# The first top-16 search of a layer's retrieval, behind the last chunk's residual instead of in front of it

## The chip, the cores and the metric

The kernel runs on one core of one Trainium2 chip. The metric is the device time of one execution in microseconds (us). Three runs of the kernel before took 3815.0, 3826.67 and 3836.09 us; the median is 3826.67 us.

## The reference

A decoder trunk of two layers over 512 tokens of width 1024, all float32. Each layer has a token mixer (stick-breaking attention with 8 heads, differential attention with 4, gates, an output projection) and then a channel mixer, each with an RMSNorm ahead of it and a conditioned gate and a residual add behind it. Around the change stands the seam between the two:

```
x = x + gate1 * y                                   # y: merged @ w_out
h = rmsnorm(x, norm2_g) * (1 + scale2) + shift2
q = h @ wq                                          # 8 heads, 2 halves of 128
scores = q . subkeys                                # 128 keys per half
s_top, i_top = top_k(scores, 16)                    # per half
best, pos = top_k(s_top[0] + s_top[1], 16)          # of the 256 sums
expert_idx = i_top[0] * 128 + i_top[1]  at pos
a = sum_d h * u[expert_idx];  act = gelu(a) * softmax(best)
y = sum_e act * v[expert_idx]
```

u and v are tables of 16384 rows of 4 KB for each layer. Each token picks 16 rows for each of 8 heads.

## The kernel before, in words

The 512 tokens are four chunks of 128. In the channel mixer chunks 0 and 1 are done sparsely: for each head and chunk ("unit", 16 of them, numbered j) VectorE (DVE) searches the best 16 keys (`topk(l, j)`), GpSimd (POOL) fetches the picked rows of u and later of v by indirect DMAs (L1218, one for each of the 16 picks, 128 rows of 4 KB, so 512 KB each) into a ring of 8 buffers, and DVE multiplies each with the token's h (L1478, for u) or adds it to a running sum (L1484, for v, into `peer_sum`). Chunks 2 and 3 are done densely: TensorE (PE) transposes all 128 tiles of u (L571) and multiplies them (L581), a gate map is made from the picks (L612), and all of v is multiplied (L628, L639). SyncE (SP) streams the tiles of u and v and the query weights by plain DMAs of 512 and 576 KB.

Every engine runs one program in a written order and meets the others at semaphores. The order that matters here:

- DVE, in front of the channel mixer: `residual(c)` for each chunk waits for the output projection of the chunk (PE, L516), adds it to x in two halves (L1653, L1655), waits for ScalarE (ACT) to sum the squares (L904), finishes the root (L1271 to L1278) and writes the normed chunk h2 (L1289, L1291). PE transposes h2 (L508), ACT copies that to hT (L910).
- The scores of unit 0 are made early, from chunk 0 alone (L526, L533), and ACT copies them to `sc0` (L932).
- PE: all of `out_rows`, then the transposes of chunks 2 and 3, then, when hT is whole, for each head: query (L548), scores (L558), and some of the tiles of the dense part.
- POOL: waits for `topk_done` of unit 0, issues the 16 gathers of its u rows; a gather n waits until row n-8 has been used. Then the u rows of unit 1, the v rows of unit 0, and so on.
- DVE, in the channel mixer (`channel_mix`): rows 0 to 9 of the gathered rows, `topk_dense(head 0, chunk 2)` which waits for the scores of head 0 (`sc_ev`), `topk(l, 1)`, rows 10 to 19, `topk_dense(head 0, chunk 3)`, and so on through the heads, ten rows between two searches. Behind the heads come rows up to 160, then `gate_maps` (one column step, L1493 and L1498, one gate step, L1509, and one or two rows for each of 32 batches), more rows, `kept_maps` (waits for ACT's and so PE's progress in the second half of the dense part, L1530), and rows to the end. `add_to_x` ends the layer.
- SP, at the same place: the first four tiles of u once the output projection is done (L461), the spill of x for chunk 3 (L462), then the query weights of head 1 (L464, two DMAs, each once the scores of head 0 are done), then tiles of u as PE frees them.
- ACT, in the heads: copies of the queries and scores, copies of the turned tiles (L1032), and at heads 2, 4 and 6 and at tile 60 one exponential for the gates of the dense part (`gates_t`, L977), which waits for DVE's searches of the heads before.

The one-hot buffer of the search (`A_ONEHOT`, columns 32512 to 33023) lies in the same memory as the end of h2's chunk 3 (columns 32000 to 33023), which is written by `residual(3)` and read by PE's transposes of chunk 3.

Of the kernel before, what the change touches and what calls it, by code (L numbers as in the profile page):

```python
# [33 lines left out]
CH = SEQ // P  # L34
# [81 lines left out]
def build(nc, io, out):  # L116
    with ExitStack() as ctx:
# [88 lines left out]
        peer_sum = mod[:, 0:GCH, :]  # L206
# [1025 lines left out]
        def _(dve):  # L1232
            def park():
                dve.sem_inc(S["parked_dve"], 1)
# [32 lines left out]
            def inv_root_mean(dst, start, total, n):  # L1267

                width = dst.shape[-1]
                a, b = newton[:, 0, 0:width], newton[:, 1, 0:width]  # L1270
                dve.tensor_scalar(a, total, 1.0 / n, EPS, ALU.mult, ALU.add)  # L1271
                dve.tensor_tensor(b, start, start, ALU.mult)
                dve.drain()
                dve.tensor_tensor(a, a, b, ALU.mult)
                dve.drain()
                dve.tensor_scalar(a, a, -0.5, 1.5, ALU.mult, ALU.add)
                dve.drain()
                dve.tensor_tensor(dst, start, a, ALU.mult)  # L1278
                dve.drain()

            def norm_gain(l, which):
                gain = mod[:, GAIN2 if which else GAIN1, :]
                dve.wait_ge(S["g_in"], 32 * l + 16 * which + 16)
                dve.wait_ge(S["mod_evac"], l * MOD_BLOCKS + (MOD_BLOCKS if which else 0) + FIRST_BLOCKS)
                dve.scalar_tensor_tensor(gain, gain, 1.0, g_row[:, :], ALU.add, ALU.mult).then_inc(S["norm_gain"], 1)

            def norm_rows(ch, which, h):
                shift, gain = (mod[:, SHIFT2, :], mod[:, GAIN2, :]) if which else (mod[:, SHIFT1, :], mod[:, GAIN1, :])
                dve.scalar_tensor_tensor(h[:, ch, :], x[:, ch, :], rstd[:, ch:ch + 1], gain, ALU.mult, ALU.mult)  # L1289
                dve.drain()  # L1290
                dve.tensor_tensor(h[:, ch, :], h[:, ch, :], shift, ALU.add).then_inc(S["norm_h"], 1)  # L1291
# [131 lines left out]
            def topk(l, j):  # L1423

                par = j % 2
                top_keys(sc0 if j == 0 else gsc[:, par, j // 2, :, :])
                top_sums(best[:, par, :])
                split_picks()
                read_picks(sel_f)
                pick_rows(l, j)  # L1430
# [105 lines left out]
            def channel_mix(l):  # L1536

                dve.wait_ge(S["tr_done"], 4 * CH * l + 4 * CH)
                park()
                for hd in range(HEADS - 1):  # L1540
                    rows(l, 20 * hd, 20 * hd + 10)
                    topk_dense(l, hd, 0)
                    if hd == 0:
                        topk(l, 1)
                    rows(l, 20 * hd + 10, 20 * hd + 20)
                    topk_dense(l, hd, 1)
                    if hd % 2 == 0 and hd > 0:
                        gates_dense(l, hd // 2 - 1)
                topk_dense(l, HEADS - 1, 0)
                topk_dense(l, HEADS - 1, 1)  # L1550
                rows(l, 20 * (HEADS - 1), 20 * (HEADS - 1) + 8)
                gates_dense(l, BLOCKS - 1).then_inc(S["pre_done"], 1)
                rows(l, 20 * (HEADS - 1) + 8, G_ROW)
                dve.wait_ge(S["pq_ev"], ND * l + ND)
                park()
                gate_maps(l)
                rows(l, G_END, KEEP0)
                kept_maps(l, 0, KEEP0)
                rows(l, KEEP0 + NB, KEEP1)
                kept_maps(l, 1, KEEP1)  # L1560
                rows(l, KEEP1 + NB, UNITS * ROWS)

            def next_norm(l, ch):

                if l < DEPTH:
                    if ch == 0:
                        norm_gain(l, 0)
                        dve.wait_ge(S["st_used"], TILES * (l - 1) + HALF + 32 + STREAM) if l > 0 else None
                    dve.wait_ge(S["sq_done"], CH * l + ch + 1)
                    inv_root_mean(rstd[:, ch:ch + 1], root0[:, ch:ch + 1], ss[:, ch:ch + 1], D)  # L1570
                    norm_rows(ch, 0, h1)
                else:
                    if ch == 0:
                        dve.wait_ge(S["g_in"], 32 * DEPTH + 16)
                    dve.wait_ge(S["out_sq"], ch + 1)
                    inv_root_mean(rstd[:, ch:ch + 1], root0[:, ch:ch + 1], ss[:, ch:ch + 1], D)
                    dve.scalar_tensor_tensor(h2[:, ch, :], x[:, ch, :], rstd[:, ch:ch + 1], g_row[:, :],
                                             ALU.mult, ALU.mult).then_inc(S["out_ready"], 1)
# [39 lines left out]
            for l in range(DEPTH):  # L1618
                if l == 0:
                    for ch in range(CH):  # L1620
                        next_norm(0, ch)
                dve.memset(bias0, 0.0).then_inc(S["zeros_done"], 1)
                dve.wait_ge(S["small_in"], 48 * l + 48)
                for c in range(2):
                    dve.tensor_tensor(lam_prod[:, c, :], lam_raw[:, 2 * c, :], lam_raw[:, 2 * c + 1, :], ALU.mult)
                dve.drain()
                dve.tensor_reduce(lam_sum[:, :], lam_prod[:, :, :], AX.X, ALU.add).then_inc(S["lam_summed"], 1)
                dve.tensor_scalar(g_sub[:, :], g_sub[:, :], lam_rest[:, bass.ds(l, 1)], None, ALU.mult)
                dve.wait_ge(S["lam_exped"], l + 1)
                dve.tensor_tensor(neg_lam[:, :], lam_exp[:, 1:2], lam_exp[:, 0:1], ALU.subtract)  # L1630
                dve.drain()
                dve.tensor_tensor(neg_lam[:, :], neg_lam[:, :], lam_init[:, bass.ds(l, 1)], ALU.subtract)
                with dve.Fori(0, TURNS) as t:
                    mix(l * TURNS + t, t)
                with dve.Fori(0, MT // 2) as m2:
                    for s in range(2):
                        m = l * MT + m2 * 2 + s
                        for b in range(2):
                            dve.wait_ge(S["sig_done"], 2 * m + b + 1)
                            dve.wait_ge(m_mm[s], 4 * (l * (MT // 2) + m2) + b + 7)  # L1640
                            dve.tensor_tensor(sig[:, s, b, :], sig[:, s, b, :], ps[:, 4 * s + 2 + b, :], ALU.mult)  # L1641
                        dve.drain()
                        dve.tensor_tensor(merged[:, bass.ds(m2 * 2 + s, 1), :].rearrange("p a n -> p (a n)"),
                                          sig[:, s, 0, :], sig[:, s, 1, :], ALU.add).then_inc(S["merged_done"], 1)
                dve.drain()
                norm_gain(l, 1)
                dve.drain()

                def residual(c):
                    for n in range(2):  # L1650
                        cols = slice(n * 512, (n + 1) * 512)
                        dve.wait_ge(S["wo_done"], 2 * CH * l + 2 * c + n + 1)
                        dve.tensor_tensor(out_tmp, ps[:, OUT_BANK[c] + n, :], mod[:, GATE1, cols], ALU.mult)  # L1653
                        dve.drain()
                        dve.tensor_tensor(x[:, c, cols], x[:, c, cols], out_tmp, ALU.add).then_inc(S["x_upd"], 1)  # L1655
                        dve.drain()
                    dve.wait_ge(S["sq2_done"], CH * l + c + 1)
                    inv_root_mean(rstd[:, c:c + 1], root0[:, c:c + 1], ss[:, c:c + 1], D)
                    norm_rows(c, 1, h2)

                for c in range(CH - 1):
                    residual(c)
                dve.wait_ge(S["sc0_ev"], 2 * l + 2)
                park()
                topk(l, 0)
                residual(CH - 1)
                dve.drain()
                dve.memset(peer_sum, 0.0)
                channel_mix(l)
                add_to_x(l)  # L1670
                dve.drain().then_inc(S["layer_done"], 1)
# [73 lines left out]
```

## Time and profile before

| | |
|---|---|
| median of three runs | 3826.67 us |
| run of the profiled execution | 3836.09 us |
| its span, from the first to the last instruction | 3825.2 us |
| busy: PE / DVE / POOL / ACT | 92% / 69% / 35% / 26% |
| mean granted clock of PE | 0.958 |
| DMA, mean over the span | 261 GB/s |

The run of 3836.09 us is the one to which a span of 3825.2 us belongs by size; 10.9 us lie around the span. Busy shares are averages over stages with different limits, so what a change is worth is read in the stage that it touches.

### The profile page before, as it was taken

Reading aid. Unit: us, or ns where it says so; the run is one execution under the profiler, and the core shown is the slowest. Engines: PE = TensorE matmul, PEld = TensorE weight load, DVE = VectorE, ACT = ScalarE, POOL = GpSimd, SP = SyncE. Lnnn points to the kernel's source line nnn. Section 1 sums busy time; section 2 is a strip of 40 time slices with the busy share of each in tenths; the row PEclk is TensorE's granted clock in tenths of the full one; section 3 lists DMA queues with packets and bytes.
Section 4 is the critical chain, followed back from the end, with each engine's and each line's share of the span. In section 5 each row is a group of like instructions: output and inputs, shape, how many; then the busy total and the mean of one; then the engine's idle time right before and its main releaser. Section 6 shows DMA issues by size and latency. Waiting matters only on the chain.

```text
span 3825.2 us, 46586 instructions
## 1 busy us (share of the span) xinstructions
PE 3500.0 (92%) x13798; PEld 2243.5 (59%) x13798; DVE 2627.4 (69%) x5631; ACT 993.2 (26%) x2169; POOL 1352.9 (35%) x1220
## 2 busy tenths in 40 slices
PE   6998998999858998999988889989997699999998
PEld 4555445777755457884445554457766544688643
DVE  5656016898898678676576640279898977687766
ACT  2333012323354002330023330123333620133200
POOL 0000002554323656566500000044443246666652
PEclk8999999999978999999989989999998799999999
DMA  5422215888756999899953222178876589999997
GB/s 220 161 104 77 95 65 180 316 308 322 284 164 237 399 399 396 331 369 388 409 214 105 100 82 104 51 264 326 314 288 253 182 302 399 402 377 364 391 392 316
DMA packets 275135, 999.41 MB, mean 261 GB/s; under 512 B 31481, under 2 KB 48377, under 8 KB 264449
## 3 DMA queue, kind: packets, MB, share of 16 engines
q0 software_dynamic: 153600, 553.72, 38.4%
q1 hardware_dynamic: 121346, 443.42, 31.0%
q8 instruction: 88, 1.44, 0.2%
q14 instruction: 101, 0.83, 0.1%
HBM read 971.85 MB, written 25.17 MB: 261 GB/s over the span
## 4 chain that ended last, share of the span: by engine, by line
PE 49%; DVE 25%; DMA 11%; issue 7%; DVEq 4%; POOL 3%; ACT 2%; another core or an unknown queue 0%; ACTq 0%; POOLq 0%; SPq 0%
PE ps L628 12%; PE ps L834 9%; PE ps L581 8%; DMA arena<-in_u_dram,idx 6%; DVE mod L1484 5%; DVE arena L1478 4%; DMA arena<-in_v_dram,idx 4%; PE ps L539 3%; PE ps L649 3%; PE ps L571 2%; PE ps L516 2%; DVE mod L1498 2%; POOL arena L1218 2%; PE ps L548 2%; PE ps L672 1%
## 5 line engine op out<-in xcount | busy, mean ns | idle before, releaser
L1218 POOL DMA_INDIRECT arena<-in_u_dram,idx x512 | 656.1, 1281 | 998.7 <-issue 392.3
L581 PE MATMUL ps<-hT,mod 128*128 128x256 f32 x4096 | 932.6, 381 | 2.7 <-issue 2.7
L628 PE MATMUL ps<-arena 128*128 128x512 f32 x1984 | 852.7, 592 | 3.6 <-DVE arena L1509 3.4
L1218 POOL DMA_INDIRECT arena<-in_v_dram,idx x512 | 600.3, 1173 | 667.6 <-DVE mod L1484 409.4
L581 PEld LDWEIGHTS ps<-hT,mod 128*128 128x128 f32 x4096 | 762.7, 191 | 97.0 <-issue 2.7
L1478 DVE CUSTOM_DVE_ANT_0 arena<-arena 128x1024 f32<-128x1024 f32 x512 | 616.8, 1223 | 240.2 <-DMA arena<-in_u_dram,idx 230.2
L1484 DVE SCALAR_TENSOR_TENSOR mod<-arena,mod 128x1024 f32<-128x1024 f32 x512 | 657.0, 1283 | 150.8 <-DMA arena<-in_v_dram,idx 119.9
L628 PEld LDWEIGHTS ps<-arena 128*128 128x128 f32 x1984 | 376.6, 190 | 477.4 <-issue 471.2
L1032 ACT COPY mod<-ps 128x512 f32<-128x512 f32 x512 | 275.9, 590 | 517.9 <-PE ps L571 372.3
L571 PE MATMUL ps<-const,arena 128*128 128x128 f32 x2048 | 269.0, 274 | 25.1 <-issue 15.7
L571 PEld LDWEIGHTS ps<-const,arena 128*128 128x128 f32 x2048 | 238.5, 141 | 59.3 <-issue 37.3
L1641 DVE TENSOR_TENSOR arena<-arena,ps 128x512 f32<-128x512 f32 x32 | 22.0, 688 | 305.7 <-PE ps L834 305.7
L834 PE MATMUL ps<-hT,arena 128*128 128x512 f32 x512 | 227.4, 603 | 2.6 <-ACT arena L1147 2.6
L548 PE MATMUL ps<-hT,arena 128*128 128x512 f32 x512 | 225.9, 600 | 2.1 <-issue 1.1
L1261 DVE SCALAR_TENSOR_TENSOR arena<-arena,c_act 128x256 f32<-128x256 f32 x384 | 184.6, 486 | 47.0 <-DMA arena<-in_ada_b_dram 17.7
L1197 POOL TENSOR_SCALAR_AFFINE_SELECT arena<-arena 128x128 f32<-128x128 f32 x32 | 10.1, 325 | 553.8 <-ACT arena L1102 553.8
L965 ACT ACTIVATE arena<-ps 128x512 f32<-128x512 f32 x128 | 76.7, 600 | 380.7 <-PE ps L581 293.8
L834 PEld LDWEIGHTS ps<-hT,arena 128*128 128x128 f32 x512 | 99.0, 194 | 127.5 <-issue 127.5
L548 PEld LDWEIGHTS ps<-hT,arena 128*128 128x128 f32 x512 | 98.5, 193 | 120.4 <-issue 119.7
L612 PE MATMUL ps<-cos_sin,mod 128*128 128x128 f32 x512 | 85.9, 337 | 86.1 <-issue 60.4
L539 PE MATMUL ps<-hT,arena 128*128 128x512 f32 x288 | 132.8, 616 | 2.6 <-ACT hT L910 1.5
L612 PEld LDWEIGHTS ps<-cos_sin,mod 128*128 128x128 f32 x512 | 79.4, 244 | 92.4 <-ACT mod L1004 46.7
(211 smaller groups left out, 3578.0 us busy)
## 6 DMA issues: line engine op xcount, KB each, us to landing
arena<-in_u_dram SPq DMA_DIRECT2D x256, 512.0 KB
arena<-in_v_dram SPq DMA_DIRECT2D x256, 512.0 KB
arena<-in_ada_w_dram SPq DMA_DIRECT2D x56, 1024.0 KB, 5.4
arena<-in_w_qkv_dram SPq DMA_DIRECT2D x48, 512.0 KB, 6.5
arena<-in_w_m_dram SPq DMA_DIRECT2D x16, 1536.0 KB, 6.3
arena<-in_w_q_dram SPq DMA_DIRECT2D x32, 576.0 KB
gate_scratch<-hT SPq DMA_DIRECT2D x64, 256.0 KB
hT<-gate_scratch POOLq DMA_DIRECT2D x128, 128.0 KB
```

The source lines that it names most:

```text
L539: last = pe.matmul(ps[:, bank, :], w_qkv[:, g, k, :], hT[:, k, :], start=(k == 0), stop=(k == KD - 1))
L548: last = pe.matmul(ps[:, c, :], q_w[:, c, k, :], hT[:, k, :], start=(k == 0), stop=(k == KD - 1))
L571: last = pe.transpose(ps[:, 4 + h, k * P:(k + 1) * P], stream[:, slot, kk * P:(kk + 1) * P], C(IDENT))
L581: last = pe.matmul(ps[:, 6 + tile // 2 % 2, tile % 2 * NT:(tile % 2 + 1) * NT], u_turned[:, tile % 2, k * P:(k + 1) * P], hT[:, k, DT0:SEQ ...
L612: last = pe.matmul(ps[:, G_BANK[s] + t // 4, t % 4 * P:(t % 4 + 1) * P], p1[:, s, t * P:(t + 1) * P], q1[s][:, t * P:(t + 1) * P], start=T ...
L628: last = pe.matmul(ps[:, 2 * c + n, :], act_t[:, e, c * P:(c + 1) * P], stream[:, slot, n * 512:(n + 1) * 512], start=(half == 0 and e == ...
L834: last = pe.matmul(ps[:, 4 * s + b, :], w_m[:, s, k0 + k, :], rhs[:, k, :], start=(k == 0), stop=(k == n - 1))
L1032: act.copy(u_turned[:, tile % 2, h * 512:(h + 1) * 512], ps[:, 4 + h, :]).then_inc(S["ut_ev"], 1)
L1218: pool.indirect_dma_start(out=ring[:, r % RING, :], out_offset=None, in_=table, in_offset=bass.IndirectOffsetOnAxis(ap=idx[:, j % 4, k:k + ...
L1261: last = dve.scalar_tensor_tensor(acc, ada_w[at % 3][:, k, :], c_act[:, k:k + 1], bias[:, cols] if k == 0 else acc, ALU.mult, ALU.add)
L1478: dve.tensor_tensor_reduce(row, row, h2[:, j % 2, :], 1.0, 0.0, ALU.mult, ALU.add, dots[:, j % 2, k:k + 1]).then_inc(S["row_used"], 1)
L1484: dve.scalar_tensor_tensor(total, row, coef[:, k:k + 1], total, ALU.mult, ALU.add).then_inc(S["row_used"], 1)
```

## The change

`topk(l, 0)` is moved. Before, DVE ran it between the residuals of chunks 2 and 3. After, DVE runs the residual of chunk 3, clears `peer_sum`, waits until PE has transposed chunk 3 (the buffer above), and only then waits for `sc0` and searches. The wait for the transposes stands in front of `channel_mix`'s own wait for the same count, which stays.

```
                 for c in range(CH - 1):
                     residual(c)
+                residual(CH - 1)
+                dve.drain()
+                dve.memset(peer_sum, 0.0)
+                dve.wait_ge(S["tr_done"], 4 * CH * l + 4 * CH)
                 dve.wait_ge(S["sc0_ev"], 2 * l + 2)
                 park()
                 topk(l, 0)
-                residual(CH - 1)
-                dve.drain()
-                dve.memset(peer_sum, 0.0)
                 channel_mix(l)
```

## Rows read from the trace of the kernel before

**Rows 1.** The page's chain that ended last, shares of the span by engine:

```profile
PE 49%; DVE 25%; DMA 11%; issue 7%; DVEq 4%; POOL 3%; ACT 2%; another core or an unknown queue 0%; ACTq 0%; POOLq 0%; SPq 0%
```

**Rows 2.** Busy time by stretch, layer 0 (us; x: instructions), from the view by windows:

```profile
core 0: us, PE busy (x) PEld busy (x) DVE busy (x) ACT busy (x) POOL busy (x), PEclk, DMA share, GB/s
648.10:1057.00 408.90, 387.65 (x1871) 302.43 (x1870) 364.16 (x975) 130.58 (x252) 183.25 (x152) 0.98 0.81 298
1057.00:1197.00 140.00, 85.96 (x512) 79.57 (x512) 134.64 (x272) 82.50 (x211) 41.06 (x32) 0.78 0.58 178
1197.00:1579.00 382.00, 368.23 (x1297) 226.58 (x1298) 273.30 (x472) 63.80 (x114) 219.59 (x176) 0.98 0.96 372
1579.00:1930.00 351.00, 350.84 (x1252) 216.40 (x1252) 245.20 (x387) 58.26 (x104) 208.06 (x200) 1.00 0.98 381
```

**Rows 3.** DVE's timeline, layer 0: start, us, engine, line, form [idle before <- releaser]

```profile
608.74 0.48 DVE L1370 MAX8 arena<-arena 128x8 f32<-128x128 f32 x2
...
619.49 0.69 DVE L1653 TENSOR_TENSOR arena<-ps,mod 128x512 f32<-128x512 f32 x1
...
628.65 1.21 DVE L1478 CUSTOM_DVE_ANT_0 arena<-arena 128x1024 f32<-128x1024 f32 x1
...
648.11 0.49 DVE L1370 MAX8 arena<-mod 128x8 f32<-128x128 f32 x2 [7.76 <-ACT mod L959]
...
1025.93 0.22 DVE L1447 TENSOR_REDUCE arena<-arena 128x4 f32<-128x64 f32 x1 [0.19 <-ACT arena L977]
...
1057.56 1.23 DVE L1493 TENSOR_TENSOR cos_sin<-iota,h_row 128x1024 f32<-128x1024 f32 x1 [0.32 <-issue]
...
1579.01 0.62 DVE L1526 TENSOR_TENSOR arena<-arena,hT 128x256 f32<-128x256 f32 x1 [21.80 <-ACT arena L965]
```

**Rows 4.** PE's timeline, layer 0:

```profile
616.30 1.04 PE L508 MATMUL ps<-const,arena 128*128 128x128 f32 x8
...
1040.71 0.88 PE L599 MATMUL ps<-const,g_row 128*128 128x128 f32 x6 [0.69 <-ACT arena L965]
```

**Rows 5.** POOL's timeline, layer 0:

```profile
619.13 1.21 POOL L1218 DMA_INDIRECT arena<-in_u_dram,idx  x1 [260.73 <-issue]
...
641.56 0.93 POOL L1218 DMA_INDIRECT arena<-in_u_dram,idx  x1 [0.30 <-issue]
...
667.26 1.01 POOL L1218 DMA_INDIRECT arena<-in_u_dram,idx  x1 [23.52 <-DVE idx L1420]
```

**Rows 6.** DVE's timeline, rows 16 and 19 of the gathered rows:

```profile
673.37 1.23 DVE L1478 CUSTOM_DVE_ANT_0 arena<-arena 128x1024 f32<-128x1024 f32 x1 [0.17 <-issue]
...
679.70 1.23 DVE L1478 CUSTOM_DVE_ANT_0 arena<-arena 128x1024 f32<-128x1024 f32 x1 [0.51 <-DMA arena<-in_u_dram,idx]
```

**Rows 7.** SP's DMAs of layer 0 behind the scores of head 0:

```profile
646.43 1.28 SPq L384 DMA_DIRECT2D arena<-in_w_q_dram  x2
648.41 27.83 SPq L393 DMA_DIRECT2D arena<-in_u_dram  x8
```

**Rows 8.** DMA queues from 704 to 712 us: packets, MB, share of 16 engines

```profile
q1 hardware_dynamic: 438, 1.62, 52.3%
q0 software_dynamic: 425, 1.56, 48.4%
```

**Rows 9.** PE's timeline, layer 1:

```profile
2501.12 1.04 PE L508 MATMUL ps<-const,arena 128*128 128x128 f32 x8
```

**Rows 10.** DVE's timeline, layer 1:

```profile
2504.72 0.69 DVE L1653 TENSOR_TENSOR arena<-ps,mod 128x512 f32<-128x512 f32 x1
...
2513.89 1.20 DVE L1478 CUSTOM_DVE_ANT_0 arena<-arena 128x1024 f32<-128x1024 f32 x1
...
2532.81 0.49 DVE L1370 MAX8 arena<-mod 128x8 f32<-128x128 f32 x2 [6.92 <-ACT mod L959]
```

**Rows 11.** ACT's exponential for head 6, layer 0:

```profile
941.61 0.26 ACT L977 ACTIVATE arena<-arena 128x64 f32<-128x64 f32 x1 [3.52 <-DVE arena L1440]
```

**Rows 12.** The stretch behind PE's idle time ahead of chunk 3, by windows:

```profile
626.40:633.50 7.10, 5.96 (x13) 3.40 (x14) 6.55 (x11) 1.17 (x2) 5.88 (x5) 0.50 1.03 420
```

## The prediction, written before the change was built or run

> **What bounds the kernel now.** I read the chain of waits first. It has 49% PE, 25% DVE and 11% DMA [rows 1], so the bound changes by stage, and the question is which engine is late at each meeting point after the moved search. The view by windows of layer 0 gives the stages [rows 2]. From 648 to 1057 us PE and DVE are both dense (387.7 and 364.2 of 408.9 us). From 1057 to 1197 us, in the gate maps, DVE is busy 134.6 of 140 us and PE 86.0. From 1197 to 1579 us PE is busy 368 of 382 us, and from 1579 to 1930 us 350.8 of 351.
>
> The timelines tell who waits where. At 648.11 us DVE has stood idle for 7.76 us, waiting for the scores of head 0, so PE is late there [rows 3]. At the next large meeting the order is the other way round: PE turns the dense picks at 1040.71 us [rows 4], and DVE comes to the first column step of the gate maps only at 1057.56 us, without a wait for PE [rows 3]. So PE and ACT are done some 15 us before DVE, and a shift of DVE between 648 and 1057 us moves the gate maps, behind them PE's value tiles, and by those the end of the layer. The wait of 21.80 us that DVE has at 1579.01 us [rows 3] does not swallow such a shift: it is a wait for PE, and PE, dense from 1197 us on, has been shifted by the same amount.
>
> **What the change takes away.** Before, the search starts at 608.74 us and delays the residual of chunk 3, whose second half starts at 619.49 us [rows 3]. PE had finished the projection by 616.30 us, when it goes on to the transposes of chunk 2 [rows 4]. The first half of the residual (two adds) fits before that, in the place where the search stood. So the residual, the norm, the transposes of chunk 3 and head 0's query come 619.49 - 616.30 = 3.2 us earlier. In layer 1 it is 2504.72 - 2501.12 = 3.6 us [rows 9, 10]. Only so much, because the 9 us of search lay mostly in DVE's wait for PE. SP's first tiles of u hang on the projection, not on DVE, and stay; the spill of chunk 3 moves with the residual, and the query weights of head 1 and the next tiles of u with PE.
>
> **What it adds: the gathers start later.** Row 0 starts today at 628.65 us, when the drain, the memset and the same wait for the transposes are over; the search now stands at that place, at 628.65 - 3.2 = 625.5 us. The new wait costs nothing of its own, since row 0 has it today; behind it on DVE's queue stands everything, but all of it needs the search first. From the search's first instruction to POOL's first gather it is 619.13 - 608.74 = 10.4 us today [rows 3, 5]. So the first gather is issued at 635.9 us instead of 619.13, 16.7 us later.
>
> Today the first ten rows were on their way during the residual, the norm and the memset, and DVE used them from 628.65 us on with hardly a gap, then waited for PE. After, DVE has nothing to do from about 635 us until row 0 lands. Nearest rows for the latency: the gather of row 16 is issued at 667.26 us and row 16 used at 673.37 us, 6.1 us later [rows 5, 6]. So row 0 is used at 642.0 us.
>
> Then the rows come at the pace of issue and DMA. The floor is POOL's: 0.93 us and a gap of 0.30, 1.24 us a row [rows 5]. Above it is the contention: SP's two DMAs of query weights are issued at 646.43 us today and the tiles of u from 648.41 us [rows 7]; after, both come 3.2 us earlier, 643.2 and 645.2 us, into the middle of the ten gathers, which today are over by then. Between rows 16 and 19, with the stream of u beside them, the pace is (679.70 - 673.37) / 3 = 2.1 us a row [rows 6]. The worst is an even split of the queues, as from 704 to 712 us: 1.56 MB of gathers in 8 us [rows 8], which for rows of 0.524 MB is 2.7 us a row. I take 1.24 us for rows 1 to 3 and 2.1 us for rows 4 to 9: row 9 is used at 642.0 + 3.7 + 12.6 = 658.3 us and finished 1.15 us later, at 659.4 us. Head 0's dense search then starts at 659.4 us, not at 648.11: 11.3 us late. PE's scores lie ready since 645 us.
>
> Layer 1 by the same steps: 2513.89 - 3.6 + 10.4 + 6.1 + 3.7 + 12.6 + 1.15 = 2544.2 us, against 2532.81 us [rows 10], so 11.4 us late. The ends: with 1.24 us for all nine steps they take 11.2 us in place of 16.3, and the delays are 6.2 and 6.3 us; with 2.7 us for rows 4 to 9 they are 14.9 and 15.0 us. The value that I take lies between, by the row nearest to it in time and place.
>
> The Trainium skill, in "DMA: Bandwidth & Descriptors", section "Anatomy of one DMA — SWDGE (gpsimd) path", puts a DMA issued from GpSimd at about 2.0 us and its bytes at 436 GB/s, which for 0.524 MB is 3.2 us; an estimate by that page, with 0.94 us on POOL, has row 0 usable after 4.1 us instead of the 6.1 us that the rows show under load, and would take 2 us from each layer's delay. The same page, section "Queues, rings and completion order", says that each DMA engine takes turns between the queues that have work; the trace agrees from 704 to 712 us, where the two queues have 52.3% and 48.4% [rows 8], and this speaks against the change, for it would make the 2.7 us pace the right one and add 3.6 us to each layer.
>
> **What is late next.** From 659 us on DVE's queue is the order of before, 11.3 us later, and PE is 3.2 us earlier. Where ACT waits for DVE inside the heads, the two are tied again: at 941.61 us ACT had waited 3.52 us for the search of head 5 [rows 11]. After, this wait grows by up to 11.3 + 3.2 us to some 18 us, of which an earlier exponential may take some. PE stands there with ACT. That alone moves PE by no more than DVE is moved, and PE had 15 us to spare at 1041 us. But an idle PE comes back with a lower clock: behind 9 us of idle time it ran 626.40 to 633.50 us at 0.50, which is the lower level of 1.2 GHz [rows 12], and lost 3.5 us of full-speed work. DVE meets PE's pace once more at 1025.93 us, with only 0.19 us to spare there [rows 3], so such a loss would reach DVE; some of it is given back by the gathers, which run ahead while DVE waits. I put it at nothing, with 3.5 us a layer as its end.
>
> **The sum.** 11.3 + 11.4 = 22.7 us. Against the profiled execution's own 3836.09 us (span 3825.2 us) it is 3858.8 us; that run is the slowest of the three, 9.4 us above their median. On the median 3826.67 us the sum gives 3849.4 us, 0.6% slower. 0.5% is 19.1 us and is about what a measurement of this kernel can tell from no change.
>
> **The rivals.**
> - *PE's gain carries through.* If PE is late at each meeting and DVE's delay finds a cover (the DMA waits between its rows, the 21.8 us at 1579.01 us), only the 3.2 and 3.6 us are left: 3826.7 - 6.8 = 3819.9 us. For it: DVE waited for PE at 648.11 us and at 1579.01 us, and PE has half of the chain. Against it: DVE is last at 1057.56 us. It decides at the first column step of the gate maps: this must start before 1057.56 us. Chance 0.10.
> - *The gathers land quickly.* The DMA queues are free at 636 us, the ten rows come at POOL's pace, and 6.2 + 6.3 = 12.5 us are added: 3839.2 us. For it: no other transfer is due before 643 us. Against it: the query weights come at 643.2 us, when four or five rows are still to be fetched. Chance 0.22.
> - *Contention and the clock at full price.* 14.9 + 15.0 us, and 3.5 us for the clock in each layer: 36.9 us, 3863.6 us. For it: the even split of the queues and the wait that grows at head 6. Against it: the 15 us that PE has to spare and the ring that refills in a wait. Chance 0.15.
> - *The wait that the change removes is not there.* The residual of chunk 3 could be held by ACT, which sums its squares behind the copies of chunk 1. Then PE gains nothing, and the search starts 3.2 us later yet: 22.7 + 6.8 = 29.5 us, 3856.2 us. Against it: ACT has nothing else to do there that does not itself wait for PE. Chance 0.03.
>
> **How the numbers follow.** The forecast has a chance of 0.50; its own range is 3841 to 3859 us (a pace of 1.7 to 2.7 us, and some us of scatter between medians). The stated range, 3834 to 3866 us, reaches below to the quick gathers with their scatter and above to contention with the clock. Slower by over 0.5%, above 3845.8 us: 0.7 of the forecast's case, a sixth of the quick gathers, all of the contention and the last: 0.35 + 0.04 + 0.15 + 0.03 = 0.57. Faster by over 0.5% would need 12 us more than PE's gain: 0.03. Within: 0.40.
>
> **What would show it.** DVE's second half of the residual of chunk 3 starts near 616.4 us and the search near 625.5 us; POOL's first gather of layer 0 starts near 636 us; DVE waits some 7 us for row 0, then 0.1 to 1.5 us before each of the next nine rows, the releaser being the DMA; the dense search of head 0 starts near 659 us with no wait for ACT; the wait of ACT L977 at head 6 is over 10 us; the first column step of the gate maps starts 11 us later than before, and the wait of DVE L1526 is still near 21.8 us. The forecast is wrong if that column step moves by less than 6 us or more than 15, or if the wait of DVE L1526 shrinks by the delay, since then the end of the layer did not move with it.

## The result, and the profile after

The changed kernel takes 3857.93 us (median of 7 runs, 3845.74 to 3871.88) against 3826.67 us (7 runs, 3814.03 to 3840.32). The ratio is 1.0087, 95% interval 1.0062 to 1.0112: the change costs some 33 us, 0.9%. The profiled execution has a span of 3870.1 us and a time of 3871.88 us, so 1.8 us lie around a span. By that the profile of before belongs to the run of 3826.67 us, not to that of 3836.09 us as I had read it, and the two profiled executions are 45 us apart, more than the medians.

The first place to look is DVE's timeline of layer 0 after, around the moved search (columns as in [rows 3]):

```profile
615.18 0.69 DVE L1653 TENSOR_TENSOR arena<-ps,mod 128x512 f32<-128x512 f32 x1 [5.41 <-PE ps L516]
...
622.66 1.76 DVE L1665 MEMSET mod<- 128x2048 f32 x1 [0.55 <-issue]
624.34 0.46 DVE L1370 MAX8 arena<-arena 128x8 f32<-128x128 f32 x2
...
639.30 1.23 DVE L1478 CUSTOM_DVE_ANT_0 arena<-arena 128x1024 f32<-128x1024 f32 x1 [5.67 <-DMA arena<-in_u_dram,idx]
641.35 1.22 DVE L1478 CUSTOM_DVE_ANT_0 arena<-arena 128x1024 f32<-128x1024 f32 x1 [0.81 <-DMA arena<-in_u_dram,idx]
...
646.77 1.23 DVE L1478 CUSTOM_DVE_ANT_0 arena<-arena 128x1024 f32<-128x1024 f32 x1 [0.56 <-DMA arena<-in_u_dram,idx]
652.28 1.23 DVE L1478 CUSTOM_DVE_ANT_0 arena<-arena 128x1024 f32<-128x1024 f32 x1 [4.27 <-issue]
654.84 1.23 DVE L1478 CUSTOM_DVE_ANT_0 arena<-arena 128x1024 f32<-128x1024 f32 x1 [1.32 <-DMA arena<-in_u_dram,idx]
...
662.51 1.23 DVE L1478 CUSTOM_DVE_ANT_0 arena<-arena 128x1024 f32<-128x1024 f32 x1 [1.32 <-DMA arena<-in_u_dram,idx]
...
663.66 0.48 DVE L1370 MAX8 arena<-mod 128x8 f32<-128x128 f32 x2
```

The residual's second half no longer waits for the search but for PE (5.41 us). The search starts at 624.34 us. DVE then waits 5.67 us for row 0, and each of the next rows ends in a wait for its gather. Row 9 is used at 662.51 us; in [rows 3] DVE had begun the dense search of head 0 at 648.11 us, now it does so at 663.66 us. POOL's and SP's timelines after give the two parts of the cause:

```profile
634.73 1.07 POOL L1218 DMA_INDIRECT arena<-in_u_dram,idx  x1 [277.65 <-issue]
```

```profile
641.90 1.28 SPq L384 DMA_DIRECT2D arena<-in_w_q_dram  x2
643.88 27.83 SPq L393 DMA_DIRECT2D arena<-in_u_dram  x8
```

The first gather comes at 634.73 us instead of 619.13 [rows 5]. The query weights and the tiles of u come at 641.90 us, 3.2 us earlier than before [rows 7] if both are counted from DVE's first residual add. At 641.90 us two rows are here, and at 643.88 us three; the rest are on their way or still to be issued. From 641.90 to 663.70 us the queues show what they shared (packets, MB, share of 16 engines):

```profile
q0 software_dynamic: 1337, 4.86, 58.5%
q1 hardware_dynamic: 957, 3.66, 41.7%
```

4.86 MB of gathers in 21.8 us is 2.35 us for a row of 0.524 MB. At heads 2 and 6 ACT waits for DVE, and PE with it. ACT's and PE's timelines after, and two stretches of the view by windows (its columns in [rows 2]):

```profile
762.43 0.26 ACT L977 ACTIVATE arena<-arena 128x64 f32<-128x64 f32 x1 [15.38 <-DVE arena L1440]
...
961.11 0.26 ACT L977 ACTIVATE arena<-arena 128x64 f32<-128x64 f32 x1 [11.97 <-DVE arena L1440]
```

```profile
765.12 1.94 PE L571 MATMUL ps<-const,arena 128*128 128x128 f32 x8 [15.73 <-ACT mod L1032]
...
961.98 1.94 PE L571 MATMUL ps<-const,arena 128*128 128x128 f32 x8 [10.50 <-ACT mod L1032]
963.72 5.06 PE L581 MATMUL ps<-hT,mod 128*128 128x256 f32 x16
968.61 1.04 PE L571 MATMUL ps<-const,arena 128*128 128x128 f32 x8
969.49 3.62 PE L581 MATMUL ps<-hT,mod 128*128 128x256 f32 x16
```

```profile
948.00:961.00 13.00, 3.48 (x17) 2.72 (x15) 12.04 (x41) 1.14 (x1) 8.22 (x7) 0.82 1.01 394
961.00:972.00 11.00, 10.02 (x44) 8.86 (x45) 10.64 (x25) 5.24 (x9) 7.74 (x5) 0.74 0.90 316
```

The wait at head 2 is new: before, ACT did not wait there, and after it waits 15.38 us in layer 0 and 8.36 us in layer 1. At head 6 the wait of ACT has grown from 3.52 us [rows 11] to 11.97 (in layer 1 from 1.33 to 12.29). Both stalls end when DVE's search is done, so what PE loses at head 2 shortens its wait at head 6, and its later times count from the second stall. From that PE comes back after 10.50 us of idle time with a granted clock of 0.74 over the next 11 us, a mix of 1.2 and 2.4 GHz. Its first transposes take 1.94 us instead of 1.04 and its first tile 5.06 instead of 3.62. These 2.3 us then reach DVE at tile 60, and the column step behind them follows:

```profile
1047.71 0.22 DVE L1447 TENSOR_REDUCE arena<-arena 128x4 f32<-128x64 f32 x1 [4.26 <-ACT arena L977]
...
1077.20 1.23 DVE L1493 TENSOR_TENSOR cos_sin<-iota,h_row 128x1024 f32<-128x1024 f32 x1 [0.32 <-issue]
...
1607.57 0.62 DVE L1526 TENSOR_TENSOR arena<-arena,hT 128x256 f32<-128x256 f32 x1 [24.76 <-ACT arena L965]
```

To compare kernels whose layers start at different times I count each instruction from DVE's first residual add of its layer (L1653; at 562.29 us before and 560.96 us after in layer 0, at 2447.10 and 2475.89 us in layer 1). The table gives how much later than before each step then is:

| step | layer 0 | layer 1 |
|---|---|---|
| residual of chunk 3, second half | -3.0 | -3.4 |
| first gather | +16.9 | +16.9 |
| row 0 used | +12.0 | +11.5 |
| dense search of head 0 | +16.9 | +16.7 |
| end of the dense search of head 5, chunk 3 | +20.8 | +18.5 |
| gate sum behind tile 60 (L1447) | +23.1 | +20.7 |
| first column step of the gate maps | +21.0 | +18.9 |
| first value tile on PE | +20.9 | +17.7 |
| `add_to_x` | +29.4 | +16.2 |

Up to the value tiles the two layers tell the same: 17 us from the rows, 2 to 4 us more in DVE's waits for gathers during the heads, 2.3 us from PE's clock, and 2 us given back by gathers that ran ahead while DVE waited. The 8.5 us that layer 0 adds later are not from the change as far as the traces show. They lie in PE's stretch from the first value tile to L1526, which took 381.2 us before, 390.1 after and between 367.2 and 391.7 us in the ten other profiled executions of this study, which have the same code there. Before and after, PE stands in it for some us between 1500 and 1550 us, at L571 mostly, with "issue" or a copy of ACT as the releaser (with "issue" at L571 10.5 us before and 16.4 us after, one wait of 11.1 us among them). All of PE's waits in the stretch add up to 14.7 us before and 23.1 us after, which is 8.4 of the 8.9 us by which it is longer. What holds PE there the profile does not name.

### The profile page after: what moved, and what is told of

It reads as the page before. It is cut to its first block, busy times and chain, and to the rows that moved or that the text cites. A ratio compares the mean times of both kernels' runs of the same rounds, so it can differ in the third digit from the quotient of the medians.

```text
span 3870.1 us, 46586 instructions
## 1 busy us (share of the span) xinstructions
PE 3508.0 (91%) x13798; PEld 2249.7 (58%) x13798; DVE 2628.0 (68%) x5631; ACT 994.5 (26%) x2169; POOL 1365.1 (35%) x1220
## 4 chain that ended last, share of the span: by engine, by line
PE 49%; DVE 23%; DMA 12%; issue 7%; DVEq 4%; POOL 3%; ACT 1%; another core or an unknown queue 1%; ACTq 0%; POOLq 0%; SPq 0%
PE ps L628 11%; PE ps L834 9%; PE ps L581 8%; DMA arena<-in_u_dram,idx 7%; DVE mod L1484 5%; DMA arena<-in_v_dram,idx 4%; DVE arena L1478 3%; PE ps L539 3%; PE ps L649 3%; PE ps L516 2%; PE ps L571 2%; POOL arena L1218 2%; DVE mod L1498 2%; PE ps L672 1%; DVEq L1486 1%
## 5 line engine op out<-in xcount | busy, mean ns | idle before, releaser
L1218 POOL DMA_INDIRECT arena<-in_u_dram,idx x512 | 665.0, 1299 | 1026.3 <-issue 413.8
L1478 DVE CUSTOM_DVE_ANT_0 arena<-arena 128x1024 f32<-128x1024 f32 x512 | 617.3, 1224 | 271.8 <-DMA arena<-in_u_dram,idx 244.8
L571 PE MATMUL ps<-const,arena 128*128 128x128 f32 x2048 | 273.2, 277 | 78.9 <-ACT mod L1032 54.7
L571 PEld LDWEIGHTS ps<-const,arena 128*128 128x128 f32 x2048 | 240.9, 143 | 112.9 <-issue 87.5
L1261 DVE SCALAR_TENSOR_TENSOR arena<-arena,c_act 128x256 f32<-128x256 f32 x384 | 184.8, 486 | 46.7 <-DMA arena<-in_ada_b_dram 17.4
L1197 POOL TENSOR_SCALAR_AFFINE_SELECT arena<-arena 128x128 f32<-128x128 f32 x32 | 10.1, 326 | 553.9 <-ACT arena L1102 553.9
L612 PE MATMUL ps<-arena,mod 128*128 128x128 f32 x512 | 84.4, 333 | 52.7 <-ACT mod L1004 27.4
```

Source lines behind the costliest of these rows:

```text
L571: last = pe.transpose(ps[:, 4 + h, k * P:(k + 1) * P], stream[:, slot, kk * P:(kk + 1) * P], C(IDENT))
L612: last = pe.matmul(ps[:, G_BANK[s] + t // 4, t % 4 * P:(t % 4 + 1) * P], p1[:, s, t * P:(t + 1) * P], q1[s][:, t * P:(t + 1) * P], start=T ...
L1218: pool.indirect_dma_start(out=ring[:, r % RING, :], out_offset=None, in_=table, in_offset=bass.IndirectOffsetOnAxis(ap=idx[:, j % 4, k:k + ...
L1261: last = dve.scalar_tensor_tensor(acc, ada_w[at % 3][:, k, :], c_act[:, k:k + 1], bias[:, cols] if k == 0 else acc, ALU.mult, ALU.add)
L1478: dve.tensor_tensor_reduce(row, row, h2[:, j % 2, :], 1.0, 0.0, ALU.mult, ALU.add, dots[:, j % 2, k:k + 1]).then_inc(S["row_used"], 1)
```

## The experiments

All times are against runs of the kernel before on the same chip. Ratios have their 95% interval.

**Take the contention away.** In the changed kernel, SP holds back head 1's weights and the next tiles until ten rows have been used (`park()` only counts up a semaphore):

```
                 for hd in range(HEADS - 1):
+                    if hd == 0:
+                        sp.wait_ge(S["row_used"], UNITS * ROWS * l + RING + 10)
+                        park()
                     load_q(hd + 1)
```

> The changed kernel, in which the plain DMAs of head 1's query weights and of the next tiles of u wait until DVE has used the first ten gathered rows. In the changed kernel row 0 is used 78.3 us after the first residual op of layer 0 and the dense search of head 0 starts at 102.7 us, 16.9 us later than before. Theory A, the first gathers are late and from row 5 on share the DMA engines with these transfers: the ten rows come at 1.3 us each, the dense search starts near 91 us (+5 against before), and about 11 us a layer come back, so the total is 3832 to 3840 us. Theory B, only the latency of a late gather counts: the search stays at 102 to 103 us and the total at 3855 to 3860 us.

3834.89 us against 3824.51, ratio 1.0039 (1.0010 to 1.0068). DVE's timeline of this kernel (L1481 is the changed kernel's L1478):

```profile
641.63 1.23 DVE L1481 CUSTOM_DVE_ANT_0 arena<-arena 128x1024 f32<-128x1024 f32 x1 [5.67 <-DMA arena<-in_u_dram,idx]
643.68 1.23 DVE L1481 CUSTOM_DVE_ANT_0 arena<-arena 128x1024 f32<-128x1024 f32 x1 [0.81 <-DMA arena<-in_u_dram,idx]
...
654.95 1.23 DVE L1481 CUSTOM_DVE_ANT_0 arena<-arena 128x1024 f32<-128x1024 f32 x1
656.23 1.23 DVE L1481 CUSTOM_DVE_ANT_0 arena<-arena 128x1024 f32<-128x1024 f32 x1
657.54 1.23 DVE L1481 CUSTOM_DVE_ANT_0 arena<-arena 128x1024 f32<-128x1024 f32 x1
658.69 0.48 DVE L1373 MAX8 arena<-mod 128x8 f32<-128x128 f32 x2
```

Row 0 waits as long as in the changed kernel, 5.67 us, but the last rows come at 1.28 us each instead of 2.56. The dense search is 9.6 us late in layer 0 and 7.6 us in layer 1 instead of 16.9 and 16.7, and the column step 6.9 and 6.7 us. So late gathers alone cost the 8 to 10 us and the shared DMA engines about as much again. The rows did not come at 1.3 us throughout, as theory A had said: with no other transfer issued it is 15.9 us from row 0 to row 9 in layer 0 and 13.8 us in layer 1, 1.8 and 1.5 us a row. From 641.63 to 658.70 us of layer 0 the DMA engines were nearly full with the gathers alone (packets, MB, share of 16 engines), 1.5 us for a row:

```profile
q0 software_dynamic: 1627, 5.93, 95.9%
```

The wait of SP has a price of its own, since PE then stands for its next tile (L574 is the changed kernel's L571), 9.98 us in layer 0 and 2.95 in layer 1:

```profile
669.68 1.97 PE L574 MATMUL ps<-const,arena 128*128 128x128 f32 x8 [9.98 <-DMA arena<-in_u_dram]
```

**Late gathers alone.** In the kernel before, POOL waits for the first query of head 0; the search stays where it was:

```
                     pool.wait_ge(S["topk_done"], l * UNITS + j + 1)
+                    if j == 0:
+                        pool.wait_ge(S["query_done"], 2 * HEADS * l + 1)
+                        park()
```

> The kernel before, with the search where it was; only GpSimd waits for the first query of head 0 before the first gather of a layer, so the gathers start some 20 us later and nothing else is moved. Theory A, late gathers alone cost the time: the dense search of head 0 starts 18 to 22 us late, the first column step of the gate maps 20 to 25 us late, and the total is 3860 to 3875 us. Theory B, the order on VectorE is the cause (the search between the norm and the rows), not when the gathers start: the dense search is late by under 8 us and the total below 3842 us.

3869.24 us, ratio 1.0126 (1.0073 to 1.0179). The first gather is 20.7 and 20.0 us late, the dense search 16.2 and 19.1, the column step 16.8 and 21.7. Both steps lie below the lower end of theory A's ranges in layer 0 and inside them in layer 1. The order on DVE is that of the kernel before, and the loss is the changed kernel's: the column steps are 38.5 us late in sum against 39.8, and the intervals of the two ratios overlap. Theory B has fallen.

**Half of the delay.** The same with `S["tr_done"], 4 * CH * l + 4 * CH` in place of the query:

> The kernel before, in which GpSimd waits for the transposes of chunk 3 before the first gather of a layer: the gathers start about 10 us late, half of the 20 us tried before, and nothing else is moved. Theory A, DVE's wait of 7.8 us for the scores is cover and only what lies beyond it costs: row 0 is used near 636 us, the rows come at 1.3 us before the query weights start at 646 us, the dense search of head 0 starts 0 to 3 us late, the total is 3822 to 3832 us. Theory B, each us of delay of the gathers costs its share: half of 45 us, the total is 3845 us or more.

3834.43 us against 3823.36, ratio 1.0024 (1.0002 to 1.0047). The first gather is 10.4 us late in both layers, the dense search 2.6 and 3.0, the column step 3.7 and 6.1. It starts like this in layer 0, with no idle time for ACT's scores left:

```profile
652.13 0.48 DVE L1373 MAX8 arena<-mod 128x8 f32<-128x128 f32 x2
```

So the first ten us of delay are nearly covered by DVE's wait of 7.8 us [rows 3] at the dense search, and the next ten cost 13.6 and 16.0 us there. They cost more than ten, which fits that only then the rows meet SP's transfers: here SP's weights come at 647.79 us, when DVE is done with seven of the ten rows. The total is a little above theory A's range, since the heads add 1 to 3 us here too.

**PE's gain alone.** In the kernel before, the search goes the other way, in front of the residual of chunk 2:

```
-                for c in range(CH - 1):
+                for c in range(CH - 2):
                     residual(c)
                 dve.wait_ge(S["sc0_ev"], 2 * l + 2)
                 park()
                 topk(l, 0)
+                residual(CH - 2)
                 residual(CH - 1)
```

> The kernel before, with the first search in front of the residual of chunk 2 instead of behind it, so that the residual of chunk 3 is as early as in the changed kernel (second half 3.0 us earlier in layer 0, 3.4 us in layer 1) and the gathers start earlier (by about 13 us), not later. Theory A, DVE before the heads is held by PE: the dense search of head 0, the first column step and the end of each layer are 3 us earlier, total 3818 to 3823 us. Theory B, PE's gain is lost further on because DVE is late at other meetings: the column step does not move and the total is 3825 to 3828 us.

3806.18 us against 3824.51, ratio 0.9964 (0.9932 to 0.9996). The total lies below both theories' ranges. The residual of chunk 3 is early by the changed kernel's 3.0 and 3.4 us, the first gather 13.3 us early, and the column step 6.2 and 3.4 us early. The median said twice of what these steps account for, so it was run again:

> The early search once more (in front of the residual of chunk 2, of the kernel before), to firm its time: the column steps were 6.2 and 3.4 us earlier, and the median 18 us lower with an interval of 1 to 26 us. Theory A, the gain is what the column steps show: 3814 to 3820 us. Theory B, there is more in it (fewer transfers beside the gathers in the dense half too): 3803 to 3810 us again.

3828.99 us against 3823.36, ratio 1.0004 (0.9979 to 1.0029); column step 5.2 and 4.0 us early. Both theories missed the total. The two runs of one kernel, on different chips, differ by 23 us in their medians with 12 executions each, so its total is not shown to be better than before. What both profiles show is that PE's 3 us, when nothing else is given up for them, do reach the gate maps.

**The stall at head 6.** In the changed kernel, ACT takes the exponential for heads 4 and 5 one head later:

```
-                    if hd % 2 == 0 and hd > 0:
-                        gates_t(l, hd // 2 - 1)
+                    if hd in (2, 4, 7):
+                        gates_t(l, (2, 4, 7).index(hd))
```

> The changed kernel, in which ACT takes the exponential for the gates of heads 4 and 5 at head 7 instead of at head 6, where it waited 12.0 us for DVE and held PE up. Theory A, this stall lowers PE's clock and DVE pays for it at tile 60 (a wait of 4.3 us in layer 0, 3.9 us in layer 1): that wait falls under 1 us, the first column step is 0 to 2 us earlier (the gathers had given 2 us back), total 3852 to 3858 us. Theory B, the stall is no cause: the wait at tile 60 stays at 3 to 5 us and the total does not move.

3846.23 us against 3824.51, ratio 1.0060 (1.0030 to 1.0091). ACT waits for nobody there, and the gate sum of tile 60 has no wait:

```profile
977.99 0.26 ACT L977 ACTIVATE arena<-arena 128x64 f32<-128x64 f32 x1
```

```profile
1039.96 0.22 DVE L1447 TENSOR_REDUCE arena<-arena 128x4 f32<-128x64 f32 x1
```

The total is below theory A's 3852 to 3858 us, and the column step is 10.1 and 15.1 us late instead of 21.0 and 18.9, far more than the 0 to 2 us that theory A gave back. But in this execution the dense search of head 0 already was less late in layer 0 (10.9 us instead of 16.9; 15.7 in layer 1), though no code before it differs. PE stood there at its first tiles, and SP issued the next tiles of u only behind that, 90.8 us after DVE's first residual add instead of 82.9 in the changed kernel:

```profile
651.33 1.09 PE L571 MATMUL ps<-const,arena 128*128 128x128 f32 x4 [3.60 <-issue]
654.83 1.11 PE L571 MATMUL ps<-const,arena 128*128 128x128 f32 x4 [2.41 <-issue]
```

```profile
646.00 2.07 SPq L384 DMA_DIRECT2D arena<-in_w_q_dram  x2
654.83 28.66 SPq L393 DMA_DIRECT2D arena<-in_u_dram  x8
```

So the rows met less of SP's stream in layer 0; why PE stood, the profile does not name. The new wait at head 2 is gone as well in layer 0 and 1.91 us in layer 1, so the comparison is not of head 6 alone. From the dense search to the column step it is -0.8 and -0.6 us here against +4.1 and +2.2 in the changed kernel. This difference, 4.9 and 2.8 us, is what the stalls in the heads cost at most; the rest of the 11 us between the medians isn't explained by it.

**Both remedies.**

> The changed kernel with both remedies: SP's query weights and tiles behind the first ten rows, and ACT's exponential for heads 4 and 5 at head 7. Each alone gave back about 23 us and 12 us of 33. Theory A, the loss is the late start plus contention plus the stall at head 6: what is left is the latency of the late gathers, the dense search of head 0 is 6 to 10 us late, the column step 4 to 8 us in each layer, total 3832 to 3838 us, no better than with SP's wait alone since without contention DVE is not late enough for a long stall at head 6. If the two remedies act on separate losses and simply add, the total is 3822 to 3826 us.

3839.92 us against 3823.88, ratio 1.0057 (1.0035 to 1.0078); dense search 9.2 and 7.3 us late, column step 9.0 and 8.4. The two do not add: with the contention gone, moving the exponential brings nothing (the column steps are 3.8 us later in sum than with SP's wait alone). The column step in both layers and the total, by 2 us, are above theory A's ranges.

**The wait for the transposes.** In the changed kernel, unit 0's search has a one-hot buffer in the place of the residual's temporary, so the wait is not needed, and the memset goes behind the search:

```
                 residual(CH - 1)
-                dve.drain()
-                dve.memset(peer_sum, 0.0)
-                dve.wait_ge(S["tr_done"], 4 * CH * l + 4 * CH)
                 dve.wait_ge(S["sc0_ev"], 2 * l + 2)
                 park()
                 topk(l, 0)
+                dve.drain()
+                dve.memset(peer_sum, 0.0)
...
-                read_picks(sel_f)
+                read_picks(sel_f, onehot0 if j == 0 else None)
```

> The changed kernel, in which the first search has a one-hot buffer of its own (in the place of the residual's temporary), so it needs no wait for the transposes and starts right behind the norm of chunk 3, with the memset behind it. Theory A, what counts is when the gathers start: the search, the first gather and row 0 come 2 to 3 us earlier than in the changed kernel, the dense search of head 0 too, and 4 to 8 us of the total come back, 3849 to 3854 us. Theory B, the wait for the transposes is a main cause: more than half of the loss comes back, total below 3842 us.

3848.42 us against 3823.36, ratio 1.0074 (1.0049 to 1.0098), just under theory A's range. The first gather comes 2.3 us earlier than in the changed kernel in both layers, the dense search 4.5 and 3.6 us, the column step 10.4 and 3.9 us. By the medians a fifth of the changed kernel's loss comes back (25.1 against 31.3 us), by the column steps a third (25.6 against 39.8 us). Wait and memset are the smaller part; the search behind the residual is late by itself.

**Use of DVE's idle time.** Two kernels tried to win what the study had shown: DVE's idle time of 7.8 us at the scores. At head 0 DVE takes rows 0 to 15, then the search of unit 1, the dense search, and rows 16 to 19; once with the early search and once without:

```
+                    if hd == 0:
+                        rows(l, 0, 16)
+                        dve.wait_ge(S["sc_ev"], 2 * l * HEADS + 4)
+                        park()
+                        topk(l, 1)
+                        topk_dense(l, 0, 0)
+                        rows(l, 16, 20)
...
```

> The early search (in front of the residual of chunk 2), and at head 0 DVE takes rows 0 to 15 in front of the scores, then the search of unit 1, then the dense search of head 0, then rows 16 to 19, where it took rows 0 to 9, dense search, search of unit 1, rows 10 to 19. Theory A, DVE's own stream sets the gate maps: 6 rows of 1.15 us come into DVE's idle 7.8 us and the gathers of unit 1 start earlier, so the first column step is 3 us (early search) and 4 to 6 us (rows) earlier in each layer, 3800 to 3812 us. Theory B, PE's pace at tile 60 holds DVE (DVE had 0.2 us and no more to spare there): the wait of the gate sum grows by what the rows give and the column step stays where the early search alone puts it, 3 to 6 us early, total as with the early search alone, 3806 to 3820 us.

> The kernel before with only the order of the rows at head 0 changed: rows 0 to 15, search of unit 1, dense search of head 0, rows 16 to 19. Theory A: 4 to 6 us a layer at the first column step, total 3812 to 3820 us. Theory B: the wait of the gate sum at tile 60 takes it up, total 3822 to 3828 us.

3826.69 us with the early search (1.0006, 0.9986 to 1.0027) and 3836.91 us without (1.0046, 1.0014 to 1.0079); column steps +0.9 and +0.9 us, and +7.1 and +6.6 us. Both theories missed: the order loses. ACT's, PE's and DVE's timelines of the first show why:

```profile
674.80 1.07 ACT L1032 COPY mod<-ps 128x512 f32<-128x512 f32 x2 [13.74 <-remote]
```

```profile
675.53 1.94 PE L571 MATMUL ps<-const,arena 128*128 128x128 f32 x8 [6.81 <-ACT mod L1032]
```

```profile
703.38 0.49 DVE L1370 MAX8 arena<-mod 128x8 f32<-128x128 f32 x2 [11.82 <-ACT mod L959]
```

DVE waits 11.8 us for the scores of head 1, which in the kernel before were ready 2 to 3 us before DVE came. It waits there in all four layers of the two profiles (11.8, 10.4, 8.9 and 16.2 us). Part of it is the time that the new order saved, since DVE comes 7 to 9 us sooner in three of the four layers. The rest is that the scores come 3 to 11 us later: PE stands 6.81, 3.75, 7.87 and 5.35 us at its tiles ahead of them. The gathers of unit 1 now fall into that stretch, but that they are the reason is not shown: what ACT waited for at 674.80 us the profile doesn't name.

**All together.** The sum of the two layers' delays at the first column step, beside the difference of the medians:

| kernel | layers 0 and 1, us | sum | medians |
|---|---|---|---|
| search early | -6.2, -3.4 | -9.6 | -18.3 |
| search early, again | -5.2, -4.0 | -9.1 | +5.6 |
| early, rows to 15 | +0.9, +0.9 | +1.8 | +2.8 |
| gathers 10 us late | +3.7, +6.1 | +9.8 | +11.1 |
| changed, SP waits | +6.9, +6.7 | +13.6 | +10.4 |
| rows to 15 | +7.1, +6.6 | +13.7 | +13.0 |
| changed, both remedies | +9.0, +8.4 | +17.4 | +16.0 |
| changed, exponential at head 7 | +10.1, +15.1 | +25.2 | +21.7 |
| changed, search without wait | +10.6, +15.0 | +25.6 | +25.1 |
| gathers 20 us late | +16.8, +21.7 | +38.5 | +44.7 |
| changed | +21.0, +18.9 | +39.8 | +31.3 |

But for the two early searches and the two largest delays the sum is within 4 us of the medians' difference, though it comes from one execution each. That is evidence that a delay of DVE at the column step goes through to the end once per layer, and that the 21.8 us of DVE's wait at L1526 are no cover.

## Why the prediction came out as it did

The direction and the range held, and so did the chain from the late gathers to the column step of the gate maps and the end of the layer. The point, 3849.4 us, was 8.5 us low, and the sum of 22.7 us stands against 31 to 33 us measured. But by its own sign the forecast was wrong: the column step was not to move by more than 15 us, and it moved by 21.0 and 18.9 us. What came is in its mechanism the rival of contention with the clock, which had a chance of 0.15, and the total lies inside the range because the range reached up to that rival. By its steps:

- *What is taken away.* Forecast 3.2 and 3.6 us for PE, measured 3.0 and 3.4.
- *When the gathers start.* Forecast 16.7 us later by the timeline of layer 0, measured 16.9 from the first residual add. The search was forecast at 625.5 us and came at 624.34 us in a layer that begins 1.3 us earlier.
- *The latency of row 0.* Forecast 6.1 us; measured 639.30 - 634.73 = 4.6 us. The row that I used was no latency. DVE worked on rows 10 to 15 without a gap until 673.20 us and waited only 0.17 us for row 16 [rows 6], so 6.1 us was an upper bound. The estimate of 4.1 us from the Trainium skill ("DMA: Bandwidth & Descriptors", "Anatomy of one DMA — SWDGE (gpsimd) path") was nearer than my row.
- *The pace of the rows.* This is the term that was mis-sized. Forecast 1.24 us for rows 1 to 3 and 2.1 us for rows 4 to 9, 16.3 us in all. Measured 23.2 us from row 0 to row 9: 1.9 us for rows 1 to 4, 5.5 us for row 5 and 2.56 us for each of the last four. The floor of 1.24 us is POOL's issue, which no row here reached; without SP's transfers single rows came at 1.27 to 1.3 us, but the mean was 1.4 to 1.8 us. Rows 4 to 9 took 17.5 us, 2.9 us a row, which is more than the 2.7 us of the even split that I had as the worst end. The 2.1 us came from the same misread row: if row 16 had landed before DVE came to it, the four rows took longer than the 6.3 us that I divided. POOL itself had issued them at only (673.15 - 667.26) / 3 = 2.0 us a row ([rows 5] and POOL's lines of before below). After, the issue is not what holds the last rows: row 9 was issued at 649.12 us and used 13.4 us later. The rule of the Trainium skill that a DMA engine takes turns between its queues ("DMA: Bandwidth & Descriptors", "Queues, rings and completion order") had pointed there; the trace has 58.5% and 41.7%, so both queues were served, though not evenly. So the dense search was 16.9 us late and not 11.3; the two errors have opposite signs, and the pace was the larger.

```profile
668.58 1.99 POOL L1218 DMA_INDIRECT arena<-in_u_dram,idx  x1 [0.30 <-issue]
670.87 1.98 POOL L1218 DMA_INDIRECT arena<-in_u_dram,idx  x1 [0.30 <-issue]
673.15 0.94 POOL L1218 DMA_INDIRECT arena<-in_u_dram,idx  x1 [0.30 <-issue]
```

- *What is late next.* The stall at head 6 was forecast at up to some 18 us and is 11.97, since a first part of the delay was taken at head 2, where ACT waited 15.38 and 8.36 us and the prediction had no stall. The lowered clock was put at nothing with 3.5 us as its end: it cost 2.3 us in each layer between the end of head 5's search and the gate sum, and 2 us came back, as the text said it might. The step that failed here is the claim that DVE keeps its delay exactly through the heads: it lost 4.0 and 1.8 us more in waits for gathers.
- *The rivals.* PE's gain carrying through fell at its own point, the column step at 1077.20 us instead of 1057.56. The quick gathers fell with the pace. The kernel in which SP waits comes nearest to this rival: its dense search was 9.6 and 7.6 us late where the rival had 6.2 and 6.3, and its column steps 13.6 us in sum where the rival had 12.5. Contention with the clock at full price was nearer than the forecast: 36.9 us against 22.7, with 31 to 33 measured, and a dense search 14.9 and 15.0 us late against 11.3 and 11.4, with 16.9 and 16.7 measured. Of the reasons against it, the ring that refills in a wait gave back 2 us in each layer. The residual held by ACT did not occur.
- *The own time.* The profile of before was put at the wrong run; the sum on the median was not touched by that.

## What to carry to other kernels

Ask of an instruction that is moved what it releases on another queue: the search cost DVE the same 9 us in either place, but the gathers that hang on it need a lead of latency plus transfer, and for ten rows of 512 KB that was 18 to 20 us even with no other transfer. Where the transfers then start beside others, size the pace by the shared rate and not by the issuing engine's. A wait on the critical engine covers a delay up to its own length (10 us late cost 3 us at the meeting, 20 us late cost 16 to 19), so find the length of the idle time first. And take a latency or a pace only from a row for which the engine really waited: a row that it comes to late gives a bound.

## What the runs showed of the hardware

- Gathers of 512 KB with no other transfer issued landed every 1.4 to 1.8 us on average (12.9 to 15.9 us for nine, in four layers of the two kernels in which SP waits), not every 1.24 us at which POOL can issue them; with SP's stream beside them, the last four came every 2.56 us.
- The later SP's next tiles of u came, the quicker the ten rows were, from the same first gather 73.8 to 74.0 us after DVE's first residual add. With the tiles at 82.9, 83.6, 84.9 and 90.8 us it was 23.2, 22.9, 21.4 and 17.3 us from row 0 to row 9 (the changed kernel and the one that differs from it only at head 7), and with the tiles at 96.8 to 97.9 us 12.9 to 15.9 us (the two kernels in which SP waits).
- After 10.5 us of idle time PE was granted a clock of 0.74 over 11 us and lost 2.3 us of work.
